# Order of the expert stage's indirect transfers on GpSimd: the output rows ahead of the extra weights

**Profile.** How to read it: one execution, slowest core, us unless ns; L and a number is a source line. 1 busy time by engine, 2 the same in 40 slices (tenths; PEclk the granted TensorE clock), 3 DMA queues, 4 the chain that set the end, 5 groups by cost and what they waited for, 6 DMA issues and landing times.

```text
span 690.6 us, 9261 instructions
## 1 busy us (share of the span) xinstructions
PE 641.1 (93%) x3376; PEld 536.6 (78%) x3376; DVE 472.4 (68%) x781; ACT 396.7 (57%) x673; POOL 168.0 (24%) x216
## 2 busy tenths in 40 slices
PE   5999999999999999999999998799999999999920
PEld 4788788778878888988888886688888888888810
DVE  5788995265521434425664557989999999999727
ACT  7449583355624332334342355468889898889713
POOL 7000009981000000000000001133645555445110
PEclk9999999999999999999999998789999999999975
DMA  8533343213212211112325815568687787976345
GB/s 274 183 98 61 62 108 121 62 61 77 66 62 63 62 62 61 62 62 66 118 80 210 319 45 205 171 194 276 194 298 235 256 280 231 312 259 200 123 150 233
DMA packets 73744, 104.63 MB, mean 151 GB/s; under 512 B 31649, under 2 KB 53218, under 8 KB 73570
## 3 DMA queue, kind: packets, MB, share of 16 engines
q1 hardware_dynamic: 60928, 95.57, 42.1%
q0 software_dynamic: 12672, 8.43, 4.0%
q10 hardware_dynamic: 98, 0.03, 0.0%
HBM read 123.90 MB, written 17.83 MB: 205 GB/s over the span
## 4 chain that ended last, share of the span: by engine, by line
PE 87%; DVE 8%; DMA 2%; ACT 2%; issue 1%; SPq 0%; POOLq 0%; DVEq 0%; ACTq 0%
PE bank L1628 23%; PE bank L1630 23%; PE bank L1629 22%; PE bank L2049 3%; PE bank L1778 2%; PE bank L1686 1%; DMA expert_rows<-expert_rows_hbm 1%; PE bank L1847 1%; PE bank L1837 1%; DMA x_T<-in_x 1%; DVE rank_onehot L1504 1%; PE bank L1797 1%; DVE h_lo L1091 1%; PE bank L1810 1%; PE bank L2065 1%
## 5 line engine op out<-in xcount | busy, mean ns | idle before, releaser
L1628 PE MATMUL bank<-h_hi,w_hi 128*128 128x512 f32 x304 | 123.2, 405 | 1.3 <-DVE h_lo L1091 1.3
L1630 PE MATMUL bank<-h_hi,w_lo 128*128 128x512 f32 x304 | 118.7, 391 | 0.0
L1629 PE MATMUL bank<-h_lo,w_hi 128*128 128x512 f32 x304 | 118.5, 390 | 0.0
L1388 DVE TENSOR_TENSOR gate_up_lo<-ew_raw,gate_up_hi 128x1024 fp32r<-128x1024 f32 x92 | 108.3, 1219 | 5.3 <-ACT gate_up_hi L967 5.2
L703 POOL DMA_INDIRECT unit_tokens<-ffn_rows,row_index x23 | 30.1, 1308 | 280.1 <-DVE row_index L1512 268.8
L1069 DVE TENSOR_TENSOR w_lo<-w_raw,w_hi 128x2048 fp32r<-128x2048 f32 x26 | 60.3, 2320 | 49.9 <-ACT w_hi L758 49.8
L967 ACT ACTIVATE gate_up_hi<-ew_raw 128x1024 fp32r<-128x1024 f32 x92 | 91.9, 1051 | 0.3 <-DMA ew_raw<-in_w_up,extra_weight_rows 0.3
L1628 PE MATMUL bank<-gate_up_hi,unit_in_hi 128*128 128x512 f32 x184 | 77.0, 419 | 0.8 <-DVE unit_in_lo L1539 0.8
L1630 PE MATMUL bank<-gate_up_hi,unit_in_lo 128*128 128x512 f32 x184 | 73.1, 397 | 0.0
L1629 PE MATMUL bank<-gate_up_lo,unit_in_hi 128*128 128x512 f32 x184 | 72.8, 396 | 0.0
L1628 PEld LDWEIGHTS bank<-h_hi,w_hi 128*128 128x128 f32 x304 | 57.2, 188 | 13.0 <-issue 2.1
(11 more groups left out here) (364 smaller groups left out, 1292.8 us busy)
## 6 DMA issues: line engine op xcount, KB each, us to landing
w_raw<-in_w_in SPq DMA_DIRECT2D x16, 1024.0 KB, 5.2
ew_raw<-in_w_gate SPq DMA_DIRECT2D x32, 512.0 KB, 6.5
ew_raw<-in_w_up SPq DMA_DIRECT2D x32, 512.0 KB, 5.9
ew_raw<-in_w_down SPq DMA_DIRECT2D x32, 512.0 KB, 5.0
w_raw<-in_w_out SPq DMA_DIRECT2D x4, 1024.0 KB, 5.0
expert_rows<-expert_rows_hbm SPq DMA_DIRECT2D x8, 512.0 KB, 7.2
x_T<-in_x SPq DMA_DIRECT2D x4, 512.0 KB, 5.2
w_raw<-in_w_in SPq DMA_DIRECT2D x8, 256.0 KB, 4.2
```

The costliest lines, as they stand in the source:

```text
L1388: dve.tensor_tensor(dst, eraw[slot][:, :], hi.bitcast(F32), ALU.subtract).then_inc(elo_done, 1)
L1628: pe.matmul(out_ap, lhs_hi, rhs_hi, start=first, stop=False)
L1629: pe.matmul(out_ap, lhs_hi, rhs_lo, start=False, stop=False)
L1630: return pe.matmul(out_ap, lhs_lo, rhs_hi, start=False, stop=last)
```

**Old kernel.**

| what | before |
|---|---|
| median of 3 runs | 691.04 us (690.66 to 692.43) |
| profiled execution, its own time / its span | 692.43 us / 690.6 us |
| TensorE matmul, busy in the span | 641.1 us (93%) |
| VectorE, ScalarE, GpSimd busy | 472.4, 396.7, 168.0 us |
| TensorE busy from 460 to 500, 500 to 540, 540 to 580, 580 to 620 us | 40.00 us each, granted clock 1.00 |
| VectorE, ScalarE, GpSimd busy from 500 to 540 us | 37.56, 36.29, 19.25 us |
| issue to landing of the 42 extra weight loads, min/median/max | 2.2/3.5/7.1 us |
| the same of the 23 spreads | 2.1/5.5/8.9 us |

**Task.**

```python
def hierarchical_moe(h, w_rg, b_rg, w_re, b_re, w_gate, w_up, w_down):
    t = h.reshape(b * s, d)
    grp_prob = softmax(t @ w_rg + b_rg)
    grp_p, grp_idx = lax.top_k(grp_prob, 1)
    exp_logits = (t @ w_re + b_re).reshape(-1, N_EXPERT_GROUPS, EXPERTS_PER_GROUP)
    ...
    top_logits, top_local = lax.top_k(in_group, TOP_K_IN_GROUP)
    weights = grp_p * softmax(top_logits)
    combine = ...  # (tokens, experts), two non-zero weights in a row
    for gi in range(N_EXPERT_GROUPS):
        e = slice(gi * EXPERTS_PER_GROUP, (gi + 1) * EXPERTS_PER_GROUP)
        act = silu(einsum('td,edf->tef', t, w_gate[e])) * einsum('td,edf->tef', t, w_up[e])
        out = out + einsum('tef,efd->td', act * combine[:, e, None], w_down[e])
```

**Modification.** In each pass of GpSimd's loop the fetch of unit u + 4 and the spread of unit u now stand ahead of the extra gate loads of unit u + 4 and the extra down loads of unit u + 2. In the old order the gate loads came first, then the fetch, the down loads and the spread. The extra up loads stay last. Nothing else differs.

```diff
             for u in range(UNITS):
-                load_extra(KIND_G, u + 4)
                 if u + 4 < UNITS:
                     fetch(u + 4)
+                spread(u)
+                load_extra(KIND_G, u + 4)
                 load_extra(KIND_D, u + 2)
-                spread(u)
                 load_extra(KIND_U, u + 4)
```

**Estimate beforehand.** The prediction took TensorE to bound the kernel where the change acts. Its terms were 0 removed from the path and 0 added, leaving an occasional late half: 691.3 us, range 690.2 to 693.8.

**Outcome.** Change in run time: +0.59%.

The changed kernel took 696.01 us (median of 22 runs, 691.96 to 700.33) against 692.07 us before (22 runs beside it, 689.96 to 696.44). The ratio is 1.0059, 95% interval 1.0042 to 1.0077: slower by 0.6%, about 4 us. The forecast was no change, 691.3 us, at most 693.8.

What follows compares the result with a forecast made beforehand.

Steps and rivals of the forecast that it cites:

- the earlier fetch and spread: In a GpSimd pass with extra weights: both come earlier, but no one on the path waits for either; gain 0.
- The gate loads moved later: In a pass with extra weights: the gate loads start near 520.4 and 521.9, 4.2 us later than before.
- The way to the other side: Expert stage: gate loads behind the spread land near 527, stalling about 1 us in seven units; about 698 us, slower chance 0.19.
- the one on the margin: Extra gate weights before ScalarE reads them: margin shrinks from about 5 us to about 1 us but stays positive.
- When the data are wanted: ScalarE reads the two halves of the extra gate weights at 524.73 and 525.7, half of its 2.00 us later.
- When the loads are issued: GpSimd: output ready near 518.9, spread from 519.1 to 520.1, gate loads start near 520.4 and 521.9.
- How long they take to land: Extra gate loads: 3.1 us from issue to landing, so they land at 523.5 and 525.0.

**Why the prediction was wrong.**

**Main cause.** The gate loads of the extra units were moved behind the spread of the output rows, which waits for a later event. They, and the extra loads issued behind them, now land after ScalarE is ready to split them into high and low parts. With the gate loads alone put back to the head of the pass, and the spread left early, the kernel took 691.94 us, a ratio of 0.9999 (0.9975 to 1.0023) to the kernel before, where the whole change measured 1.0059. The path is: ScalarE waits for weights, VectorE's low parts slip, and with them TensorE's matmuls; 17 units of the stage took 161.55 us instead of 157.93. The larger part of the loss lies in the one pass in which gate, down and up loads follow each other: there TensorE waited 2.20 of its 3.0 us for down weights.

**What held.** TensorE bounds the expert stage and waited for no weights there before, so the earlier fetch and spread gained nothing. The gate loads moved later about as read off: by 4.8 us the first and 5.6 us the second, where 4.2 was forecast (516.22 and 517.70 with an output that starts at 517.82 before, 549.29 and 551.54 with one that starts at 546.07 after). The way to the other side that the prediction named, gate loads that queue behind the spread's data and stall about 1 us in each of seven units, had a price of 698 us, and slower by over 0.3% had a chance of 0.19. Only a part of it acted: gate loads were late in all seven passes, but six of the seven waits for them left TensorE no wait, and most of the loss came from down loads that it did not name. That 696.0 lies close to its 698 is in part luck.

**Where it failed.** The step that failed is the one on the margin, the time by which the second half of the extra gate weights lands before ScalarE reads it. It was to shrink from about 5 us to about 1 us and stay positive. In the trace it is negative in all seven passes: ScalarE waits 0.65 to 2.04 us. Three terms of it were wrong.

- *When the data are wanted.* ScalarE was to read the second half 1 us after the first. Both halves of an extra load count on one semaphore, and ScalarE waits for the full count before the first half; the code says so and the trace shows both splits running back to back after one wait. The second half is wanted 1 us earlier, which is the whole margin.
- *When the loads are issued.* The spread was to start 0.2 us after the output and the second gate load 1.5 us after the first. The spread starts 0.80 us after the output. In six of the seven passes the first gate load took 1.94 to 2.04 us, since it starts just behind the start of a two-half split on VectorE (549.29 behind 549.12) and can't go on until the first half is over. Together this is 1.4 us: the second load was expected 3.0 us after the output and came after 4.4 (3.45 in the one quick pass).
- *How long they take to land.* The median of 3.1 us was put in as if it were the load's own. These loads carry almost no data here (the queue moved 8.43 MB, and 1024 rows fetched and spread at 4 KB are 8.39), and how long they take goes with what is under way: 2.1 us at the least, 4.2 to 6.8 us beside SyncE's 512 KB loads. In the ordinary pass of 546 us this term erred to the safe side: the second load landed in 2.2 us.

With the measured terms the ordinary pass adds up: the output ends at 547.16, the second load starts 4.38 us later and lands after another 2.2, that is 6.6 us after the output, and ScalarE is ready 5.9 us after it. It waits 0.68.

The landing time made the largest single loss where the sum did not look, since the sum took one ordinary pass for all. The pass in which gate, down and up loads follow each other pushed its down loads from 623.2 and 624.5 to 627.7 and 629.0 us, from ahead of SyncE's loads to beside them; they landed at 635.1, ScalarE waited 2.64 us and TensorE 2.20 us. With the old order in this pass alone the kernel took 693.59 us, ratio 1.0024 (1.0002 to 1.0045), so it carries roughly 0.0035 of the 0.0059; the interval is wide.

In the ordinary passes a stall costs less than it is long. Waits of 0.68 to 0.91 us, and one of 1.30, left TensorE no wait: ScalarE has 0.45 us and VectorE 0.36 us of idle time per unit, and the splits run ahead of TensorE. In the profiled execution only the wait of 2.04 us cost TensorE time in such a pass, 0.83 us.

**What stays open.** Whether the spread's data would hold back a gate load in an ordinary pass if it were issued sooner. With spreads that move nothing the changed order took 691.57 us and the old one 690.75, so the loss is all but gone, but that edit also made the issues 1.5 us earlier. As the kernel stands the late issue is enough, since the second load lands 2.2 us after it; but in a pass with quick issues the weights still came 5.9 us after the start of the spread, as against 5.8 us with slow ones, so an earlier issue alone may not help. How the loss divides between the fullest pass and the other six is also known only roughly.

**What to carry to other kernels.**

Where one engine issues in program order, an item put behind a later event delays everything behind it; price the last load of the fullest pass, not the first load of a typical one, and ask on which semaphore count its reader waits. Waiting costs nothing on the issuing engine, but what it issues late can meet the bulk loads of another queue: with the old order and a wait for the output put ahead of the gate loads, all but one of them were in time, but the up loads behind them landed in 6.8 us instead of 2.3 and 4.2, and the kernel took 700.42 us. The way to gain from an early spread would be to leave the loads where they are and move only the spread, and here even that gained nothing (691.94 us).

**What the runs showed of the hardware.**

**GpSimd's indirect issues wait for VectorE's subtractions with both inputs in SBUF.** In the changed kernel 39 issues after 455 us start within a `gate_up_lo` or `down_lo` operation (line 1388, 1.22 us, inputs `ew_raw` and the high part, both in SBUF). Every one ends 0.86 to 0.96 us after that operation's end, whenever it began, and so takes 0.99 to 2.05 us. The 45 others take 0.98 to 1.05 us, but for one of 1.36; they include those that lie in `unit_in_lo` (line 1539), whose one input is in PSUM. The kernel before shows the same (47 issues, 0.85 to 0.92 us after). The Trainium skill, SBUF — State Buffer, section Who interferes with whom, says that a VectorE instruction with two SBUF inputs contends with a GpSimd instruction that reads SBUF, and that such contention is an exclusive lock. These numbers agree, if what the issue reads are its row numbers, which lie in SBUF here; that this read is the one that is blocked is argued and not shown. The same section infers that such a VectorE instruction does not hold up the writing of descriptors; for indirect transfers the trace here decides otherwise.

**An empty transfer is as slow as the traffic around it.** With the old order in the fullest pass alone, extra loads, which by the bytes moved carry almost nothing, landed in 2.1 us before SyncE's loads were issued (624.54 and 625.83) and in 5.0 and 5.4 us beside them (628.48 and 629.80); with the old order and a wait for the output ahead of the gate loads, up loads behind SyncE's took 6.8 us. The spread just ahead of them is not what it takes: with spreads that move nothing, two such loads beside SyncE's still took 5.7 and 5.8 us. The Trainium skill, DMA: Bandwidth & Descriptors, section Queues, rings and completion order, gives a reason, in its paragraph on the transfers that SyncE and ScalarE issue: a transfer's semaphore increment lands only after every earlier write of that DMA engine, across its queues. The late landings agree with it; no run here took SyncE's loads away, so the reason is not shown by itself.
